# The first recurrence of a transformer layer: key norms inside the projection, another order of the preparation, modulation chunks in fours

### What does this kernel compute?

```python
w = -jax.nn.softplus(-(w0 + jnp.tanh(wd) @ w_decay_up)) - 0.5
a = jax.nn.sigmoid(a0 + ad @ a_up)
g = jax.nn.sigmoid(gd) @ g_up
kk = (k * k_k).reshape(B, S, H, N)
kk = kk / jnp.maximum(jnp.linalg.norm(kk, axis=-1, keepdims=True), 1e-12)
k = k * (1.0 + (a - 1.0) * k_a)
decay = jnp.exp(-jnp.exp(heads(w)))

def step(state, inp):
    r_t, d_t, k_t, v_t, kk_t, a_t = inp
    sa = jnp.einsum('bhij,bhj->bhi', state, -kk_t)
    state = (state * d_t[:, :, None, :] + sa[..., None] * (kk_t * a_t)[:, :, None, :]
             + v_t[..., None] * k_t[:, :, None, :])
    return state, jnp.einsum('bhij,bhj->bhi', state, r_t)

bonus = jnp.sum(r_h * k_h * r_k, axis=-1, keepdims=True) * v_h
y = y + bonus
```

### What does the change do?

- Squares, sums, root and inverse of the key norms, the spread of the inverse to the heads, and the tanh and sigmoid of the low-rank inputs move into the last three chunks of the first projection. The key is then normed by one operation out of the accumulator.
- Most of the selection rounds of the second token block (`strike_best`, `select_struck`) move from the projection's end to behind the state steps.
- GpSimd leaves the preparation. The key scaling goes to ScalarE and VectorE; the bonus product goes to ScalarE and GpSimd in the solver, its matmul and last product to the first state step.
- Decay scans start by quarter; a constant goes into the scale of the exponentials.
- Modulation multiplies four chunks at once, so 6 groups of 8 units instead of 8. Two groups (16 units) stand in the preparation instead of four (32 units). The numbers of units in the levels and the steps stay.

```diff
@@ -420,15 +419,15 @@
             def modulate(self, pe, count):
                 for _ in range(count):
-                    third, k = divmod(self.done, KD)
-                    three = [Chunk(self.place, 3 * third + j, 3 * third + j, None) for j in range(3)]
+                    four, k = divmod(self.done, KD)
+                    chunks = [Chunk(self.place, 4 * four + j, 4 * four + j, None) for j in range(4)]
                     if k == 0:
-                        for at in three:
+                        for at in chunks:
                             pe.wait_ge(fill[at.slot], at.filled)
-                        if third:
-                            pe.wait_ge(*reached("mod_copied", 3 * third))
-                    for j, at in enumerate(three):
-                        last = pe.matmul(mod_place(bank[MOD_BANKS[third]], j)[:, CH:2 * CH], c_act[:, k:k + 1], ring[:, at.slot, k * CH:(k + 1) * CH],
+                        if four:
+                            pe.wait_ge(*reached("mod_copied", 4 * four))
+                    for j, at in enumerate(chunks):
+                        last = pe.matmul(mod_place(bank[MOD_BANKS[four]], j)[:, CH:2 * CH], c_act[:, k:k + 1], ring[:, at.slot, k * CH:(k + 1) * CH],
                                          start=(k == 0), stop=(k == KD - 1))
                         if k == KD - 1:
                             last.then_inc(multiplied, 1)
...
@@ -568,8 +569,8 @@
-        MOD_BANKS = (7, 2, 3, 2, 7, 7, 7, 7)
-        MODS_FRONT, MODS_LEVELS, MODS_SOLVED, MODS_STATE = 32, (2, 2, 2, 2, 0), (4, 3, 3, 3), (4, 2, 2, 3)
+        MOD_BANKS = (7, 6, 7, 7, 7, 7)
+        MODS_FRONT, MODS_LEVELS, MODS_SOLVED, MODS_STATE = 16, (2, 2, 2, 2, 0), (4, 3, 3, 3), (4, 2, 2, 3)
         def mods_before(step, part):
...
@@ -1232,25 +1233,17 @@
             rope(3, 4, 16)
             st.end()
-            pool.wait_ge(*reached("token_shifted", 1))
-            pool.wait_ge(*reached("a_gate_ready", 4))
-            pool.wait_ge(*reached("one_less_ka_ready", 1))
-            for m in range(RT):
-                pool.tensor_scalar(k2[:, m, :], a_gate[:, m, :], v("k_a", m), one_less_ka[:, m:m + 1], ALU.mult, ALU.add) \
-                    .then_inc(sig("pool_scaled"), 1)
-            pool.wait_ge(*reached("pool_scaled", 4))
-            pool.tensor_tensor(k2, k2, proj[:, T_K:T_K + RT, :], ALU.mult).then_inc(sig("k2_ready"), 1)
-            pool.wait_ge(*reached("k2_ready", 1))
-            link(pool.tensor_tensor(bonus, k2, proj[:, T_R:T_R + RT, :], ALU.mult))
-            for m in range(RT):
-                pool.tensor_scalar(bonus[:, m, :], bonus[:, m, :], v("r_k", m), None, ALU.mult).then_inc(sig("bonus_terms"), 1)
-            st.end()
-            def spread_carry(lv):
+            st.end()
+
+            def between_masks(lv):
                 if lv == 0:
                     for j in range(CHUNKS - 1):
-                        pool.tensor_tensor(carry_mask[:, j], carry[:, :, j:j + 1].to_broadcast([P, RT, P]), spread(const("head_ones"), RT), ALU.mult) \
+                        pool.tensor_tensor(carry_mask[j], carry[:, :, j:j + 1].to_broadcast([P, RT, P]), spread(const("head_ones"), RT), ALU.mult) \
                             .then_inc(sig("carry_spread"), 1)
-            rwkv_solver.pool(pool, spread_carry)
+                if lv == 1:
+                    pool.wait_ge(*reached("bonus_scaled", 1))
+                    pool.tensor_tensor(bonus, bonus, proj[:, T_R:T_R + RT, :], ALU.mult).then_inc(sig("bonus_terms"), 1)
+            rwkv_solver.pool(pool, between_masks)
             st.end()
             st.end()
@@ -1305,6 +1298,11 @@
                 at = Chunk(place, j, j, None)
                 if j + 1 < len(FIRST):
                     split_in.head(act, at.after())
+                if j == 15:
+                    act.wait_ge(*reached("kk_summed", 1))
+                    act.activation(rs[:, :], bank[6][:, 0:S], ACT.Sqrt).then_inc(sig("kk_norm"), 1)
+                    act.activation(tanh_wd[0:64, :], proj[0:64, T_WA, :], ACT.Tanh).then_inc(sig("lora_in"), 1)
+                    act.activation(sig_gd, proj[:, T_G, :], ACT.Sigmoid).then_inc(sig("lora_in"), 1)
                 act.wait_ge(multiplied, at.n + 1)
                 act.activation(proj[:, tile:tile + 2, :], bank[at.parity].rearrange("p (m t) -> p m t", t=S), ACT.Copy if j < 15 else ACT.Sigmoid) \
                    .then_inc(evacuated, 1)
@@ -1314,18 +1312,15 @@
                     for i in range(2 * b + 2):
                         per = 4 // (b + 1)
                         act.activation(relu_s[b][:, i * per:(i + 1) * per, :], scores_in((2, 4)[b], b, i), ACT.Relu).then_inc(sig("idx_relu"), 1)
+                if j == 13:
+                    act.wait_ge(*reached("token_shifted", 1))
+                    for m in range(RT):
+                        ins = act.activation(w4(8)[:, m, :], proj[:, T_K + m, :], ACT.Square, scale=v("k_k", m))
+                    ins.then_inc(sig("kk_squared"), 1)
             place.skip(len(FIRST), split=True)
             st.end()
             aside = Aside(place, 7)
-            act.wait_ge(*reached("token_shifted", 1))
-            act.activation(tanh_wd[0:64, :], proj[0:64, T_WA, :], ACT.Tanh).then_inc(sig("lora_in"), 1)
-            act.wait_ge(*reached("kk_raw", 1))
-            act.activation(sq, kk, ACT.Square).then_inc(sig("kk_squared"), 1)
-            act.activation(sig_gd, proj[:, T_G, :], ACT.Sigmoid).then_inc(sig("lora_in"), 1)
-            aside.copy_modulation(act, 3)
-            act.wait_ge(*reached("kk_summed", 1))
-            act.activation(rs[:, :], bank[6][:, 0:S], ACT.Sqrt).then_inc(sig("kk_norm"), 1)
             act.wait_ge(*reached("lora_out", 1))
             for m in range(RT):
                 act.activation(decay_log[:, m, :], bank[m // 2][:, m % 2 * S:(m % 2 + 1) * S], ACT.Sigmoid, bias=v("w0", m)) \
@@ -1333,32 +1328,40 @@
             for m in range(RT):
                 act.activation(a_gate[:, m, :], bank[2 + m // 2][:, m % 2 * S:(m % 2 + 1) * S], ACT.Sigmoid, bias=v("a0", m)) \
                    .then_inc(sig("a_gate_ready"), 1)
+            act.wait_ge(*reached("a_gate_ready", 4))
+            act.wait_ge(*reached("one_less_ka_ready", 1))
+            for m in range(RT):
+                act.activation(k2[:, m, :], a_gate[:, m, :], ACT.Identity, scale=v("k_a", m), bias=one_less_ka[:, m:m + 1]).then_inc(sig("k2_scaled"), 1)
+            act.activation(small[:, 250:251], const("ones")[:, 0:1], ACT.Exp)
+            act.wait_ge(*reached("lora_out", 2))
             act.activation(g_gate, psum[:, 4:6, :].rearrange("p b (m t) -> p (b m) t", t=S), ACT.Copy).then_inc(sig("g_copied"), 1)
+            act.wait_ge(*reached("cum_ready", 1))
+            act.activation(e2, cum, ACT.Exp, scale=-LOG_DECAY).then_inc(sig("exps"), 1)
+            act.activation(e1, cum, ACT.Exp, scale=LOG_DECAY).then_inc(sig("exps"), 1)
+            act.wait_ge(*reached("cum_ready", 2))
+            act.activation(e3, cum_prev, ACT.Exp, scale=LOG_DECAY).then_inc(sig("exps"), 1)
+            act.activation(carry, carry, ACT.Exp, scale=LOG_DECAY).then_inc(sig("exps"), 1)
             act.wait_ge(*reached("v_turned", 2))
             act.activation(v_tok, psum[:, 0:2, :], ACT.Copy)
-            aside.copy_modulation(act, 6)
-            act.wait_ge(*reached("cum_ready", 1))
-            act.activation(e1, cum, ACT.Exp).then_inc(sig("exps"), 1)
-            act.activation(e2, cum, ACT.Exp, scale=-1.0).then_inc(sig("exps"), 1)
-            act.wait_ge(*reached("cum_ready", 2))
-            act.activation(e3, cum_prev, ACT.Exp).then_inc(sig("exps"), 1)
-            act.activation(small[:, 0:12], small[:, 0:12], ACT.Exp).then_inc(sig("exps"), 1)
-
-            aside.copy_modulation(act, 12)
+            aside.copy_modulation(act, 4)
             act.wait_ge(*reached("bk_turned", 2))
             act.activation(bk_tok, psum[:, 2:4, :], ACT.Copy)
             act.wait_ge(*reached("bk_turned", 4))
-            act.wait_ge(*reached("ar_ready", 1))
-            act.wait_ge(*reached("bonus_terms", 4))
-            act.activation(bk_tok_1[0:HD], psum[0:HD, 6:8, :], ACT.Copy)
-            st.end()
+            act.activation(bk_tok_1[0:HD], psum[0:HD, 4:6, :], ACT.Copy)
+            aside.copy_modulation(act, 8)
+            st.end()
+            act.wait_ge(*reached("k2_ready", 1))
+            for m in range(RT):
+                ins = act.activation(bonus[:, m, :], k2[:, m, :], ACT.Identity, scale=v("r_k", m))
+            ins.then_inc(sig("bonus_scaled"), 1)
+
             def copy_x(c):
                 part = slice(HD * (c % 2), HD * (c % 2) + HD)
                 act.wait_ge(*reached("x_made", c + 1))
                 act.activation(xs[part], bank[(6, 1)[c // 2]][part], ACT.Copy, scale=-1.0).then_inc(sig("x_copied"), 1)
             def between_levels(lv):
-                aside.copy_modulation(act, (MODS_FRONT + sum(MODS_LEVELS[:lv + 1])) // KD * 3)
```

(153 more changed lines are left out.)

### Where does the old version spend its time?

One profiled execution on the slowest core, in us unless ns is written; L12 is line 12 of the kernel. 1 busy time (PEld: TensorE's weight loads), 2 busy tenths in 40 slices (PEclk: granted clock), 3 DMA queues, 4 the chain that ended last, 5 costly groups with the idle time before them and its releaser, 6 DMA issues. The chain is left out here.

```text
span 1698.8 us, 37286 instructions
## 1 busy us (share of the span) xinstructions
PE 1547.9 (91%) x15434; PEld 1250.3 (74%) x15434; DVE 929.7 (55%) x1099; ACT 756.0 (45%) x923; POOL 135.0 (8%) x75
## 2 busy tenths in 40 slices
PE   5998699988998979999999988889999898999996
PEld 4996477887998969999888777876555454555552
DVE  3497623164544355864511233556777676777774
ACT  2344224433443336743110324333667575776673
POOL 0322510000433000000210000000000000000000
PEclk8999899988999989999899999999999999999998
DMA  7556627332554434454112222464999999999993
GB/s 229 165 181 195 220 93 232 124 124 92 181 179 167 171 104 147 152 174 150 51 51 75 75 100 74 132 223 174 386 408 378 354 406 384 408 408 375 408 404 124
DMA packets 197323, 360.10 MB, mean 212 GB/s; under 512 B 12221, under 2 KB 140586, under 8 KB 197034
## 3 DMA queue, kind: packets, MB, share of 16 engines
q1 hardware_dynamic: 197162, 357.82, 58.8%
HBM read 355.03 MB, written 1.05 MB: 210 GB/s over the span
## 5 line engine op out<-in xcount | busy, mean ns | idle before, releaser
L351 PE MATMUL psum<-proj_r 128*128 128x256 f32 x1504 | 381.1, 292 | 34.4 <-DVE proj_r L336 18.7
L352 PE MATMUL psum<-proj_r 128*128 128x256 f32 x1504 | 378.3, 290 | 0.0
L320 DVE TENSOR_TENSOR ring_r<-ring,proj_r 128x2048 fp32r<-128x2048 f32 x94 | 221.8, 2360 | 207.8 <-ACT proj_r L315 207.0
L351 PEld LDWEIGHTS psum<-proj_r 128*128 128x128 f32 x1504 | 299.9, 199 | 38.4 <-issue 28.3
L352 PEld LDWEIGHTS psum<-proj_r 128*128 128x128 f32 x1504 | 299.7, 199 | 0.0
L2142 DVE COPY ring<-proj 128x2048 f32 x189 | 226.7, 1222 | 116.2 <-PE psum L2768 57.4
L315 ACT ACTIVATE proj_r<-ring 128x2048 fp32r<-128x2048 f32 x94 | 179.4, 1908 | 122.1 <-PE psum L355 121.8
L355 PE MATMUL psum<-proj_r,ring_r 128*128 128x256 f32 x1504 | 197.3, 284 | 3.2 <-DVE ring_r L320 3.1
L1617 ACT ACTIVATE ring<-proj 128x1024 f32 x188 | 191.4, 1051 | 13.6 <-issue 9.2
L355 PEld LDWEIGHTS psum<-proj_r,ring_r 128*128 128x128 f32 x1504 | 188.6, 193 | 3.8 <-DVE ring_r L320 3.8
L452 PE MATMUL psum<-u,ring 128*128 128x256 f32 x704 | 168.2, 388 | 7.1 <-ACT proj L1451 6.1
(11 more groups left out here) (484 smaller groups left out, 2203.1 us busy)
## 6 DMA issues: line engine op xcount, KB each, us to landing
ring<-in_w_in SPq DMA_DIRECT2D x65, 1024.0 KB, 5.1
proj<-in_w_exp_gate SPq DMA_DIRECT2D x128, 512.0 KB, 7.7
proj<-in_w_exp_up SPq DMA_DIRECT2D x128, 512.0 KB, 10.1
proj<-in_w_exp_down SPq DMA_DIRECT2D x128, 512.0 KB, 8.5
ring<-in_w_ada SPq DMA_DIRECT2D x24, 1024.0 KB, 8.1
ring<-in_w_ffn_in SPq DMA_DIRECT2D x22, 1024.0 KB, 5.1
ring<-in_w_ffn_out SPq DMA_DIRECT2D x11, 1024.0 KB, 4.8
ring<-in_w_out SPq DMA_DIRECT2D x8, 1024.0 KB, 4.9
```

The lines of the kernel that those rows point to most:

```text
L320: dve.tensor_tensor(ring_r[:, at.slot, :], ring[:, at.slot, :], self.heads[at.buffer].bitcast(F32), ALU.subtract) \
L351: pe.matmul(dst, w, xh, start=start, stop=False, skip_group_check=True)
L352: pe.matmul(dst, w, xl, start=False, stop=False, skip_group_check=True)
```

### How long did it take before?

| what | value |
|---|---|
| median of the timed runs | 1698.98 us |
| the profiled execution, its time | 1700.59 us |
| its span | 1698.8 us |
| TensorE matmul busy | 1547.9 us, 91% |
| VectorE busy | 929.7 us, 55% |
| ScalarE busy | 756.0 us, 45% |
| GpSimd busy | 135.0 us, 8% |
| DMA, mean over the span | 212 GB/s |
| preparation: first matmul after its opening barrier, to the first product of the solver | 150.27 to 192.56 us |

### What was expected?

The prediction took TensorE to bound the kernel, also after the recurrence, so time won in the preparation would reach the end. 19.2 us won less 12 given back left about 7: 1692 us, range 1682 to 1698.

### Faster or slower?

Run time stayed within half a per cent, down by 0.32%.

The changed kernel takes 1693.36 us (median of 20 runs, 1689.19 to 1699.49) against 1698.8 us for the kernel before (20 runs, 1690.85 to 1704.16). The ratio is 0.9968, with a 95% interval of 0.9956 to 0.9981: 5.4 us won, between 3.2 and 7.5. The span of the profiled execution fell from 1698.8 to 1692.5 us.

The account below looks back on a forecast made before the run.

Parts of the forecast that it names:

- The preparation is shortened by 19.2 us: Preparation before the solver: earlier norms and only two modulation groups start the solver at an estimated 173.3 us, 19.2 us won.
- The bonus matmuls stay on TensorE's path, 1.9 us: State step: the bonus matmuls, moved there, still take about 1.9 us of TensorE's path, given back from the saving.
- Six ring slots hold only half of the next group of four, so TensorE waits 3.1 and 6.0 us: State steps: two of four chunks are issued only when a group ends, so TensorE stalls 3.1 and 6.0 us.
- The lower clock behind the waits costs about a microsecond: State steps, behind the two stalls: TensorE's lower clock adds about a microsecond to the loss.
- About 7 us reach the end: Whole kernel: 19.2 us won in the preparation less 12 given back leaves about 7 us won, 1692 us.
- The forecast's case for the slower side: Chunks share the queue and land after about 16 us: stalls 11 and 14 us, preparation 8 us longer, 1708 us.

### Why the prediction came near, and which step of it failed

The forecast was 1692 us, and the median is 1693.36. Its steps, one by one ("before" and "after" stand for the kernel before and the changed one; each was traced twice):

- *The preparation is shortened by 19.2 us.* Near: the solver's first product came at 173.75 us, forecast 173.3, which is 18.8 us earlier than before in the first pair of traces and 17.2 in the second. Three details were off. The second group began at 167.51 us right behind TensorE's transposes, not near 166 on the landing of its weights. The barrier ahead of the preparation did not open 1 us sooner (the first matmul behind it started at 150.27 us before and 150.45 after), and the group that took 5.62 us before was not at the low clock throughout: the granted clock was 0.51 in its first 4.2 us and 1.00 in its last 1.5. Two chains held the preparation: four modulation groups, the last of which waited 7.8 us for weights, and the norms, decays and products on VectorE and GpSimd. With only the fours put into the kernel before, the solver opened 6.2 us earlier, held by GpSimd's product, and the kernel took 1704.4 us, ratio 1.0020 to the kernel before. With only the new order it opened 8.4 us earlier, held by the weights, and the kernel took 1699.41 us, ratio 1.0004. Neither is faster; together they open the solver at 173.75 us. What each piece of the new order is worth was not measured.
- *The bonus matmuls stay on TensorE's path, 1.9 us.* Right: 1.99 us in the first state step.
- *Six ring slots hold only half of the next group of four, so TensorE waits 3.1 and 6.0 us.* Right: 3.56 and 6.40 us.
- *The lower clock behind the waits costs about a microsecond.* This step failed. TensorE ran at half clock for about 12 us after the first wait and 6 us after the second, and the slow matmuls cost 5.4 and 2.8 us, 8.2 in all. The wait of 3.56 us thus cost 9. That price is not fixed: with only the fours put into the kernel before, a wait of 3.69 us cost 5.6, as the clock rose again after 3.9 us of work.
- *About 7 us reach the end.* The sum behind this did not hold. Some smaller terms were missing. About 3.5 us were won at the solver's end: 1.5 by a shorter idle time of TensorE (1.88 us before, 0.40 after) and 2 where the kernel before ran at low clock (L2352, eight matmuls, 2.07 us there and 1.16 after). About 1 us was lost behind the state steps to selection on VectorE and larger copies. With these, 18.8 and 3.5 won less 2.0, 10.0, 8.2 and 1.1 lost leave about 1 us at the output projection, not 7; the two pairs of traces show 1.1 us won and 0.9 lost there. The rest of the 5.4 us lies behind it: 1.7 us are the turning of the modulation rows, 24 records for 32, which the forecast left out. The remaining 3.7 us are not placed. From that turning to the end the work is the same in all kernels, and it took 1281 to 1288 us in seven traces, so two pairs cannot place them, and they may be partly chance. That the total came so near is luck in good part: a term of 8 us was put at 1, and others that the sum lacked made up for it.

The forecast's case for the slower side was also added up wrongly: stalls of 11 and 14 us in place of 3 and 6, and a preparation 8 us longer, add 24 us to 1692, so that it gives 1716 us and not 1708.

The main cause of the measured outcome: the change opens the solver 18.8 us earlier and loses 18.2 us in two state steps, 10.0 of them in waits for weights and 8.2 in slow matmuls at the low clock behind them. This was shown by moving the modulation units of the changed kernel alone, so that each group ends before the next one's chunks are needed. The waits fell from 9.96 to 0.36 us, the granted clock in the state steps was 1.00 where it had been 0.51 and 0.56, and all 18.2 us came back in these steps. Of them 4.6 were lost again at the start of the next projection, to a longer wait for ScalarE and slow matmuls behind it. The kernel took 1682.65 us, a ratio to the kernel before of 0.9894 (0.9865 to 0.9924) where the changed kernel has 0.9968.

### What carries over to other kernels?

Where two chains hold a stage, price them together: each part of this change alone opened the solver 6 to 8 us earlier, both together 18.8, and neither part alone shortened the kernel. When a group of loads grows, count how much of the next group fits beside it in the ring: four of six slots turned a double buffer into half of one, and a mere regrouping of the same matmuls was worth about twice the change itself (10.7 us by the medians, against 5.4). Price a short wait of TensorE by the slow matmuls behind it as well as by its own length: four such waits of 3.6 to 6.7 us cost 1.9 to 5.4 us more than their length.

### What did the runs show of the hardware?

- Four chunks multiplied side by side cost the same time as three: 64 records in 3.63 us, as 48 did before.
- A VectorE operation on two fp32 SBUF tensors (128x1024) took 3.25 to 3.37 us beside a GpSimd product, and 1.22 us in the changed kernel, where GpSimd was idle. The Trainium skill, page "SBUF — State Buffer", section "Who interferes with whom", states that such a VectorE operation and a GpSimd operation that reads SBUF block each other; the trace agrees: in the kernel before, both such VectorE operations ended 1.1 us after the GpSimd product beside them, about the length of one that ran alone.
- After a wait of 3.56 us the granted clock was 0.51 for about 12 us, after one of 6.40 us 0.56 for about 6 us, and in another kernel, after one of 3.69 us, 0.50 for 3.9 us: the length of the wait did not tell the length of the slow stretch. The kernel before also drew 0.91 and 0.96 in the same stretch (1050 to 1130 us) of two executions. The Trainium skill, page "TensorE: Matmul & The Clock Gate", section "What's actually happening", calls the number of slow matmuls at the start of a kernel "run-variable"; the traces show the same in the middle of one.
